# The last three expert blocks of a mixture of experts are summed by token on the chip, and the gather of the others runs under the last weights

## The chip, the cores and the metric

The kernel runs on one core of a Trainium2 chip. The metric is device time in microseconds (us), lower is better; one number stands for a whole execution of the program. Engines are named as the profile names them: PE is TensorE (matrix products and transposes), DVE is VectorE, ACT is ScalarE, POOL is GpSimd, SP is SyncE. SP, ACT and POOL issue DMAs; in the profile their queues are q1 (SP), q10 (ACT) and q0 (POOL).

## The reference, cut to what matters

One step of a trunk of two layers over 384 tokens of 1024 values in float32: 128 context tokens and 256 latent tokens. Each layer is a mixer (layer 0: two scans, GLA and RWKV; layer 1: latent and differential attention) and then a mixture of 16 experts, two per token, chosen within one of four groups. Both parts are modulated by vectors (shift, scale, gate) that are worked out from the conditioning.

```python
for li in range(DEPTH):
    mod = (jax.nn.silu(cond) @ w_mod[li] + b_mod[li])[:, None, :]
    sh1, sc1, g1, sh2, sc2, g2 = jnp.split(mod, 6, axis=-1)
    h = rms_norm(x, norm_g[li, 0]) * (1.0 + sc1) + sh1
    ...
    x = x + g1 * mix.astype(x.dtype)
    h = rms_norm(x, norm_g[li, 1]) * (1.0 + sc2) + sh2
    x = x + g2 * moe(h, moe_w_router, moe_b_router, moe_w_gate[li], moe_w_up[li], moe_w_down[li]).astype(x.dtype)
...
def moe(h, w_router, b_router, w_gate, w_up, w_down):
    ...
    gates = jnp.einsum('nk,nke->ne', top_w, jax.nn.one_hot(top_idx, N_EXPERTS, dtype=jnp.float32))
    hidden = jax.nn.silu(jnp.einsum('nd,edf->nef', t, w_gate)) * jnp.einsum('nd,edf->nef', t, w_up)
    out = jnp.einsum('nef,efd->nd', hidden * gates[..., None].astype(hidden.dtype), w_down)
```

## The kernel before

Tokens lie in three tiles of 128. A mixture starts with the route: VectorE ranks the experts by load and gives every chosen (token, expert) pair a row in a table in DRAM, `dispatched` (`Xd`); GpSimd scatters the tokens' rows there. The experts are then worked in order of load as 16 blocks: the first 6 hold up to 96 rows each, the other 10 up to 64. Pairs that don't fit would go to overflow blocks (`n_extra`, read from a table by every engine, which then branches); in this data there are none.

A block is three products against 2 MB of weights each (gate, up, down). SP loads the weights through six places on the chip and waits at each load until the place's last reader is done. GpSimd loads a block's rows from `dispatched`, TensorE transposes them (`rows_T`), multiplies gate and up (`gate_up`), transposes the hidden values (`hidden_T`) and multiplies down (`down`); ScalarE and VectorE copy accumulators between these steps (`rows_copy`, `silu`, `hidden`, `hidden_copy`, `out_copy`). ScalarE's `store` copies half of a block's result, waits for VectorE's half and stores both to `expert_out` (`Yd`) in DRAM with three DMAs. The engines run at a lag of about a block, in loops; the last blocks are written out singly.

After block 15's store has landed ScalarE signals `y_all`, and GpSimd issues six indirect gathers, for each token tile t its two rows per token from `expert_out`. ScalarE scales the first by its weight (`chosen`), and VectorE adds the second with its weight, multiplies by the gate and adds to x (`combine`).

In layer 0, the next layer's first products then need three modulation chunks (`mods_gap`: 2 MB of weights each, loaded by SP behind the last block's weights). `mod_rows` multiplies them on TensorE, `mod_row` copies the result on ScalarE, `mod_columns` turns it into columns on TensorE, `mod_chunk` adds the bias on VectorE. TensorE multiplies a chunk's rows ahead of the columns of the one before, and all of it stands ahead of the scaling on ScalarE. Then x is normalized by tile (`square`, `norm_rows`), transposed and modulated (`modulated`), and the next layer's input projection starts. Layer 1's mixture ends with the store of x.

Every operation is recorded by a helper, so in the profile most instructions of an engine carry one line: L691 all products on TensorE and L694 its transposes, L1549 ScalarE's functions, L2020 to L2033 VectorE's, L651 the gathers; the block loops' steps have lines of their own (L1810 to L1829, L2438 to L2456).

## Time and profile before

| what | value |
|---|---|
| time, median of 3 runs | 1537.16 us (1536.29 to 1537.21) |
| the profiled execution: time | 1537.25 us |
| the profiled execution: span from first to last instruction | 1535.1 us |
| mean granted TensorE clock | 0.928 |
| busy share of the span: PE, DVE, ACT, POOL | 87%, 34%, 22%, 11% |
| mean DMA rate | 231 GB/s |

The span is the time between the first and the last instruction; the execution's own time is 2.15 us longer. A busy share is a mean over stages with different limits: the mixtures' blocks (about 620 to 875 us and 1252 to 1508 us) are full of weight transfers, the mixers hardly move anything. Where a stage is bound is read from what ends last there.

### The profile page before, as it was taken

The numbers are of one execution on the slowest core, as the hardware profiler recorded it, in microseconds if no ns is written. First come the engines' busy times: TensorE is split into PE (matmuls) and PEld (weight loads), VectorE is DVE, ScalarE is ACT, GpSimd is POOL, SyncE is SP. The second block draws the span as 40 slices with busy tenths as digits, with TensorE's granted clock in tenths as the row PEclk, the third lists the DMA queues.
The fourth block names the chain that finished last, engine by engine and source line by source line (L and its number), as shares of the span: only waits on it lengthen the run. The fifth ranks groups of instructions, "written<-read, shape, count | busy, mean of one in ns | idle before, by whom it ended". The sixth has DMA issues, their size and how long they took to land.

```text
span 1535.1 us, 39002 instructions
## 1 busy us (share of the span) xinstructions
PE 1331.9 (87%) x16936; PEld 930.6 (61%) x16936; DVE 522.5 (34%) x1150; ACT 337.9 (22%) x671; POOL 164.0 (11%) x236
## 2 busy tenths in 40 slices
PE   5987899989999998999978669967999889998772
PEld 2446774458888657898545424544665679974441
DVE  1332452235446755011110043448455341111103
ACT  2232211133333113000100032433442310010001
POOL 2003320013433001000000021010000010000001
PEclk7998999999999998999999969989779899999996
DMA  9857426431111143999999972226214459999995
GB/s 394 313 189 227 150 90 230 155 118 51 58 58 58 57 174 152 346 368 393 388 398 398 426 288 100 76 92 232 110 55 165 175 200 342 396 387 400 397 419 199
DMA packets 41890, 354.05 MB, mean 231 GB/s; under 512 B 5675, under 2 KB 10619, under 8 KB 23440
## 3 DMA queue, kind: packets, MB, share of 16 engines
q1 hardware_dynamic: 21456, 302.11, 50.1%
q0 software_dynamic: 8480, 27.74, 5.3%
q10 hardware_dynamic: 11808, 22.03, 4.4%
q8 instruction: 119, 1.95, 0.5%
q14 instruction: 27, 0.22, 0.0%
HBM read 320.84 MB, written 31.01 MB: 229 GB/s over the span
## 4 chain that ended last, share of the span: by engine, by line
PE 70%; DMA 14%; issue 7%; DVE 5%; ACT 3%; SPq 0%; ACTq 0%; POOLq 0%; DVEq 0%; POOL 0%
PE PB L691 64%; DMA arena<-in_w_moe 7%; PE PB L694 6%; DMA ring<-in_w_moe 4%; DVE arena L2020 3%; ACT arena L1549 1%; DMA ring<-in_w_mix 1%; DMA ring<-in_w_mod 1%; DVE small L2033 1%; DMA expert_out<-arena 1%; DVE x L2020 0%; DVE arena L2027 0%; DMA arena<-expert_out,rows_i 0%; ACT L1549 0%; ACT ring L1549 0%
## 5 line engine op out<-in xcount | busy, mean ns | idle before, releaser
L691 PE MATMUL PB<-arena 64*64 64x64 f32 (+6 forms) x9852 | 510.8, 297 | 58.6 <-DMA arena<-in_w_moe 29.0
L691 PEld LDWEIGHTS PB<-arena 64*64 64x64 f32 (+3 forms) x9852 | 417.9, 133 | 146.4 <-issue 83.5
L691 PE MATMUL PB<-ring,hT 128*128 128x512 f32 (+1 forms) x720 | 312.5, 589 | 7.4 <-DVE hT L2023 3.6
L691 PEld LDWEIGHTS PB<-ring,hT 128*128 128x128 f32 x720 | 136.5, 193 | 166.4 <-issue 161.4
L691 PE MATMUL PB<-ring,arena 128*32 128x256 f32 (+2 forms) x3456 | 201.5, 389 | 27.3 <-DMA ring<-in_w_moe 24.6
L691 PEld LDWEIGHTS PB<-ring,arena 128*32 128x32 f32 x3456 | 149.1, 112 | 71.5 <-issue 22.6
L1549 ACT ACTIVATE arena<-PB 128x256 f32<-128x256 f32 (+3 forms) x217 | 106.6, 491 | 351.6 <-PE PB L691 297.8
L694 PE MATMUL PB<-cst,arena 128*128 128x128 f32 (+2 forms) x742 | 116.1, 298 | 45.9 <-ACT arena L1549 22.0
L694 PEld LDWEIGHTS PB<-cst,arena 128*128 128x128 f32 (+2 forms) x742 | 89.1, 156 | 90.8 <-issue 47.0
L2445 DVE TENSOR_TENSOR arena<-arena,PB 128x256 f32<-128x256 f32 (+1 forms) x32 | 15.1, 471 | 305.6 <-PE PB L691 292.4
L2020 DVE TENSOR_TENSOR arena<-arena,PB 128x256 f32<-128x256 f32 (+1 forms) x116 | 51.0, 440 | 91.2 <-PE PB L691 87.9
L543 POOL TENSOR_TENSOR arena<-arena,cst 128x256 f32<-128x256 f32 x72 | 48.9, 696 | 278.0 <-DVE arena L2020 241.1
L691 PE MATMUL PB<-ring,scT 128*32 128x512 f32 x384 | 59.6, 739 | 21.5 <-DMA ring<-in_w_mod 15.7
L2020 DVE TENSOR_TENSOR arena<-arena 128x512 f32<-128x512 f32 (+7 forms) x120 | 68.3, 569 | 10.5 <-ACT arena L1549 6.4
L2030 DVE COPY arena<-PB 128x512 f32<-128x512 f32 (+5 forms) x60 | 30.9, 515 | 102.2 <-PE PB L691 94.1
L1810 ACT ACTIVATE arena<-PB 128x384 f32<-128x384 f32 x32 | 15.7, 491 | 223.8 <-PE PB L694 152.9
L2456 DVE COPY arena<-PB 128x256 f32<-128x256 f32 (+1 forms) x32 | 15.2, 474 | 121.1 <-PE PB L691 121.1
L1816 ACT ACTIVATE arena<-PB 128x256 f32<-128x256 f32 (+1 forms) x32 | 13.6, 424 | 154.6 <-PE PB L691 154.6
L646 POOL DMA_DIRECT2D arena<-dispatched x20 | 10.2, 512 | 308.5 <-PE PB L694 308.5
L1823 ACT ACTIVATE arena<-PB 128x256 f32<-128x256 f32 (+1 forms) x32 | 13.6, 424 | 132.9 <-PE PB L691 132.9
L1549 ACT ACT_TABLE_LOAD x27 | 34.6, 1283 | 36.7 <-DVE small L2023 19.4
L1549 ACT ACTIVATE gate<-PB 128x512 f32<-128x512 f32 x40 | 23.9, 597 | 68.5 <-PE PB L691 68.0
(150 smaller groups left out, 933.7 us busy)
## 6 DMA issues: line engine op xcount, KB each, us to landing
arena<-in_w_moe SPq DMA_DIRECT2D x50, 2048.0 KB, 17.4
ring<-in_w_moe SPq DMA_DIRECT2D x46, 2048.0 KB, 15.6
ring<-in_w_mod SPq DMA_DIRECT2D x24, 2048.0 KB, 8.4
ring<-in_w_mix SPq DMA_DIRECT2D x22, 2048.0 KB, 8.3
dispatched<-gate ACTq DMA_DIRECT2D x1, 8320.0 KB, 40.7
arena<-dispatched POOLq DMA_DIRECT2D x20, 256.0 KB, 9.3
expert_out<-gate ACTq DMA_DIRECT2D x1, 3456.0 KB, 15.6
expert_out<-arena ACTq DMA_DIRECT2D x12, 288.0 KB, 8.8
```

Source lines behind the costliest of these rows:

```text
L543: nc.gpsimd.tensor_tensor(out, a, b, ALU.mult).then_inc(*tick("pool", *name))
L691: return nc.tensor.matmul(out, lhsT, rhs, start=start, stop=stop, **k)
L694: return nc.tensor.transpose(out, in_, ident[0:n, 0:n])
L1549: step(nc.scalar.activation(out, in_, f, **k), *name)
L1810: nc.scalar.activation(xT[:, b, 0:4 * CAP], PB[:, 0, 0:4 * CAP], ACT.Copy).then_inc(L["S"]["xT_a"], 1)
L1816: nc.scalar.activation(sil[:, b, 0:n], PB[:, 2 + b, 0:n], ACT.Silu).then_inc(L["S"]["silu"], 1)
L1823: nc.scalar.activation(yb[:, b, 0:n], PB[:, 6, 0:n], ACT.Copy).then_inc(L["S"]["y_a"], 1)
L2020: step(V.tensor_tensor(out, a, b, op), *name)
L2030: step(V.tensor_copy(out, a), *name)
L2033: step(V.tensor_reduce(out, a, AX.X, op), *name)
L2445: V.tensor_tensor(hid[:, b, 0:n], sil[:, b, 0:n], PB[:, 4 + b, 0:n], ALU.mult).then_inc(L["S"]["hid"], 1)
L2456: V.tensor_copy(yb[:, b, n:2 * n], PB[:, 7, 0:n]).then_inc(L["S"]["y_v"], 1)
```

## The change

The results of the three last blocks (`LAST` = 13, 14, 15) no longer go to DRAM. In the route VectorE builds for each of them a table by token (`slotsT`: the token's weight where its row's place matches, else 0; 24 operations a layer); TensorE transposes it (`spread_T`, nine transposes), ScalarE and VectorE copy it to `spread`, and TensorE multiplies it with the block's result (`combine`, six products of 64 rows a block, summed over the three blocks in six accumulator banks). Blocks 13 to 15 of a token read zeros in its gathered rows (two more blocks of zeros are stored at the start), so gather and sum can be added.

The gathers wait for the stores of blocks 11 and 12 alone, and for `extra_done`, which takes the place of `y_all`: the check for overflow blocks and its branch move on all engines to behind block 12. The gathers land in `hT` and `htok`. VectorE adds the gathered rows of tile 0 between the copies of blocks 13 and 14, the others after the sum of the tile before. In layer 0 ScalarE's scaling of the third tile (`chosen(l, 2)`) now stands ahead of the three `mod_row`, and TensorE works each modulation chunk to its end before the next. SP no longer waits for the gathers ahead of the next layer's input weights, nor for `y_all`.

```diff
-        yg = slots_x[:, 0:6 * D].rearrange("p (c d) -> p c d", c=6)
...
-        hots = [hot[:, 0, :, :], hot[:, 1, :, :], route_w[:, 1600:1600 + TILES * CAP].rearrange("p (t n) -> p t n", t=TILES)]
+        hots = [hot[:, 0, :, :], hot[:, 1, :, :], None]
+        spread = take(3 * NTOK).rearrange("p (c n) -> p c n", c=3)
+        hots[2] = spread[:, 0, 0:TILES * CAP].rearrange("p (t n) -> p t n", t=TILES)
+        slotsT = [route_w[:, a:a + NTOK].rearrange("p (t n) -> p t n", t=TILES) for a in (300, 684, 1536)]
+        yg = [hT[:, :].rearrange("p (t d) -> p t d", t=TILES), htok]
+        LAST = NE - 3
...
             experts(0)
-            sp.wait_ge(sem(f"combined{TILES - 1}"), 32)
             for item in stream[first + len(mods_gap):]:
...
-                pool.wait_ge(*when("y_all", l))
+                pool.wait_ge(*when("extra_done", l))
+                for c in (LAST - 2, LAST - 1):
+                    pool.wait_ge(*stores_of(L, y_st[c % 2], L["stores"][1][c % 2], None, c))
                 for t in range(TILES):
                     for ch in range(2):
                         pool.indirect_dma_start(
-                            yg[:, 3 * ch + t, :], None, Yd,
+                            yg[ch][:, t, :], None, Yd,
                             bass.IndirectOffsetOnAxis(ap=rows_i[:, 3 * ch + t:3 * ch + t + 1], axis=0))\
                             .then_inc(sem(f"combined{t}"), 16)
...
+            def spread_T(l):
+
+                pe.wait_ge(*when("slotsT", l))
+                for n, bank in enumerate((1, 2, 4)):
+                    for t in range(TILES):
+                        ins = tp(PB[:, bank, 128 * t:128 * t + 128], slotsT[n][:, t, :])
+                    ins.then_inc(*tick("pe", "spreadT", l, n))
+
+            def combine(L, l, c):
+
+                n, b = c - LAST, c % 2
+                pe.wait_ge(*when("tokens_of", l, n))
+                pe.wait_ge(*steps_of(L, "y_a", None, c))
+                pe.wait_ge(*steps_of(L, "y_v", None, c))
+                for t in range(TILES):
+                    for h in range(2):
+                        r = slice(64 * h, 64 * h + 64)
+                        ins = mm(PB[:, 2 * t + h, :], spread[r, n, 128 * t:128 * t + 128], yb[r, b, 0:512], n == 0, n == 2,
+                                 skip_group_check=True)
+                    ins.then_inc(*tick("pe", "combine", l, n, t))
...
                 n_extra = nc.tensor.value_load(xtab[0:1, 31:32], min_val=0, max_val=NX)
+                down(L, None, LAST - 1, 0, SMALL)
                 with pe.If(n_extra > 0):
...
+                rows_T(L, None, LAST + 1, 0)
+                hidden_T(L, None, LAST, 1, SMALL, 1)
+                gate_up(L, None, LAST + 1, 0, SMALL)
+                rows_T(L, None, LAST + 2, 1)
+                down(L, None, LAST, 1, SMALL)
+                hidden_T(L, None, LAST + 1, 0, SMALL, 1)
+                pe.wait_ge(*steps_of(L, "xT_v", None, LAST + 2))
+                spread_T(l)
+                gate_up(L, None, LAST + 2, 1, SMALL)
+                hidden_T(L, None, LAST + 2, 1, SMALL, 0)
+                pe.wait_ge(*steps_of(L, "hT_v", None, LAST + 2))
+                for n in range(3):
+                    pe.wait_ge(*when("tokens_of", l, n))
+                combine(L, l, LAST)
+                down(L, None, LAST + 1, 0, SMALL)
+                combine(L, l, LAST + 1)
+                down(L, None, LAST + 2, 1, SMALL)
+                combine(L, l, LAST + 2)
+                for t in range(TILES):
+                    for h in range(2):
+                        reader[2 * t + h] = ("sum", l, t)
                 if l == 0:
-                    for m, ln in enumerate(mods_gap + [None]):
-                        if ln:
-                            for h in range(2):
-                                mod_rows(*ln, h, 2 + m % 2)
-                        if m:
-                            mod_columns(*mods_gap[m - 1], 4 + (m - 1) % 2, (m - 1) % 2)
-                pe.wait_ge(*when("y_all", l))
+                    for m, ln in enumerate(mods_gap):
+                        for h in range(2):
+                            mod_rows(*ln, h, 6 + m % 2)
+                        mod_columns(*ln, 6 + m % 2, m % 2)
...
-                for n in (NE - 2, NE - 1):
-                    store(L, None, n, n % 2, slice(n * SMALL + FULL * GRP, (n + 1) * SMALL + FULL * GRP), SMALL)
                 n_extra = nc.scalar.value_load(xtab[0:1, 31:32], min_val=0, max_val=NX)
+                store(L, None, LAST - 1, 0, slice((LAST - 1) * SMALL + FULL * GRP, LAST * SMALL + FULL * GRP), SMALL)
                 with act.If(n_extra > 0):
...
-                fn(small[:, 254:255], small[:, 75:76], ACT.Copy, "y_all", l)
-                if l == 0:
-                    for m, ln in enumerate(mods_gap):
-                        mod_row(*ln, 2 + m % 2, m % 2)
+                    act.wait_ge(*stores_of(X, X["stores"][0][0], X["stores"][1][0], None, NX - 1))
+                fn(small[:, 254:255], small[:, 75:76], ACT.Copy, "extra_done", l)
+                rows_copy(L, None, LAST + 1, 0)
+                silu(L, None, LAST + 1, 0, SMALL)
+                rows_copy(L, None, LAST + 2, 1)
+                y_copy(L, l, LAST)
+                for n, bank in ((0, 1), (2, 4)):
+                    act.wait_ge(*when("spreadT", l, n))
+                    fn(spread[:, n, :], PB[:, bank, 0:NTOK], ACT.Copy, "tokens_of", l, n)
+                silu(L, None, LAST + 2, 1, SMALL)
+                chosen(l, 0)
+                y_copy(L, l, LAST + 1)
+                y_copy(L, l, LAST + 2)
+                chosen(l, 1)
+                if l:
...
+            def y_copy(L, l, c):
+
+                b = c % 2
+                act.wait_ge(*steps_of(L, "dn", None, c))
+                if c == LAST + 2:
+                    act.wait_ge(*when("combine", l, 0, TILES - 1))
+                else:
+                    act.wait_ge(*stores_of(L, y_st[b], L["stores"][1][b], None, c - 2))
+                nc.scalar.activation(yb[:, b, 0:256], PB[:, 6, 0:256], ACT.Copy).then_inc(L["S"]["y_a"], 1)
...
-                chosen(l, 0)
-                chosen(l, 1)
                 if l == 0:
                     square(1, 0, 0, "x_moe", 0, 0)
-                chosen(l, 2)
+                    chosen(l, 2)
+                    mod_row(*mods_gap[0], 6, 0)
+                    square(1, 0, 1, "x_moe", 0, 1)
+                    mod_row(*mods_gap[1], 7, 1)
+                    mod_row(*mods_gap[2], 6, 0)
                 end("act", f"moe{l}")
                 if l == 0:
+                    act.wait_ge(*when("mulA", 1, 0))
                     modulated(1, 0, (0,))
-                    for t in (1, 2):
-                        square(1, 0, t, "x_moe", 0, t)
-                        modulated(1, 0, (t,))
+                    square(1, 0, 2, "x_moe", 0, 2)
+                    modulated(1, 0, (1, 2))
...
+                for n in range(3):
+                    ts(key, rk, float(LAST + n), None, ALU.is_equal, None)
+                    tt(v16(c2[:, 0:48]), v16(picked), bc(key, 1, TILES), ALU.mult)
+                    red(c2[:, 48:51], v16(c2[:, 0:48]))
+                    tt(v16(c2[:, 0:48]), v16(gw), bc(key, 1, TILES), ALU.mult)
+                    red(c2[:, 51:54], v16(c2[:, 0:48]))
+                    for t in range(TILES):
+                        ts(slotsT[n][:, t, :].rearrange("p (a n) -> p a n", a=2), bc(M("slots")[:, 0:SMALL], 1, 2),
+                           c2[:, 48 + t:49 + t], c2[:, 51 + t:52 + t], ALU.is_equal, ALU.mult,
+                           *(("slotsT", l) if (n, t) == (2, TILES - 1) else ()))
...
+                    dve.wait_ge(*stores_of(X, X["stores"][0][0], X["stores"][1][0], None, NX - 1))
+                rows_copy(L, None, LAST + 1, 0)
+                hidden_copy(L, None, LAST, 1, SMALL)
+                hidden(L, None, LAST + 1, 0, SMALL)
+                rows_copy(L, None, LAST + 2, 1)
+                out_copy(L, None, LAST, 1, SMALL)
+                hidden_copy(L, None, LAST + 1, 0, SMALL)
+                dve.wait_ge(*when("spreadT", l, 1))
+                cp(spread[:, 1, :], PB[:, 2, 0:NTOK], "tokens_of", l, 1)
+                hidden(L, None, LAST + 2, 1, SMALL)
+                hidden_copy(L, None, LAST + 2, 1, SMALL)
+                combine_rows(l, 0)
+                out_copy(L, None, LAST + 1, 0, SMALL)
+                out_copy(L, None, LAST + 2, 1, SMALL, l)
+
+            def combine_rows(l, t):
                 dve.wait_ge(*when("chosen0", l, t))
                 dve.wait_ge(sem(f"combined{t}"), 32 * (l + 1))
                 dve.wait_ge(*when("gate", l, 1, 3))
-                y0, y1 = yg[:, t, :], yg[:, 3 + t, :]
-                stt(y0, y1, gatek[:, 3 + t:4 + t], y0, ALU.mult, ALU.add)
-                tt(y0, y0, gatev[:, 0 if t == 0 else 1, 1, :], ALU.mult)
-                tt(xv[:, t, :], xv[:, t, :], y0, ALU.add, "x_moe", l, t)
+                y0, y1 = yg[0][:, t, :], yg[1][:, t, :]
+                stt(y1, y1, gatek[:, 3 + t:4 + t], y0, ALU.mult, ALU.add)
+                if t == 0:
+                    tt(y1, y1, gatev[:, 0, 1, :], ALU.mult)
+                    tt(xv[:, t, :], xv[:, t, :], y1, ALU.add)
+
+            def combine(l, t):
+                y1 = yg[1][:, t, :]
+                if t:
+                    combine_rows(l, t)
+                dve.wait_ge(*when("combine", l, 2, t))
+                total = PB[:, 2 * t:2 * t + 2, :].rearrange("p b n -> p (b n)")
+                if t:
+                    tt(y1, y1, total, ALU.add, "sum", l, t)
+                    tt(y1, y1, gatev[:, 1, 1, :], ALU.mult)
+                else:
+                    tt(y1, total, gatev[:, 0, 1, :], ALU.mult, "sum", l, t)
+                tt(xv[:, t, :], xv[:, t, :], y1, ALU.add, "x_moe", l, t)
...
                         if t:
-                            modulated(1, 0, (t - 1,))
+                            mod_chunk(*mods_gap[t - 1], 5 + t)
+                        if t == 2:
+                            mod_chunk(*mods_gap[2], 6)
+                            modulated(1, 0, (0,))
                         norm_rows(1, 0, t, t)
                 if l == 0:
-                    modulated(1, 0, (2,))
+                    modulated(1, 0, (1, 2))
...
```

On the queue of GpSimd, at the end of layer 0's mixture, the kernel before has the last loads of block rows, the loop's end, the six gathers and then a load for layer 1:

```order
L646 ISA [waits blk_xT_p]
L646 DMA arena<-dispatched 64x1024
L643 REGISTER_ALU
L643 COMPARE_AND_BRANCH
L651 DMA arena<-expert_out,rows_i 128x1024 [waits act]
L651 DMA arena<-expert_out,rows_i 128x1024 x5
L521 DMA arena<-in_rows_odd 128x1088 [waits dve,act,pe]
```

In the changed kernel the same place reads:

```order
L655 ISA [waits blk_xT_p]
L655 DMA arena<-dispatched 64x1024
L652 REGISTER_ALU
L652 COMPARE_AND_BRANCH
L662 DMA hT<-expert_out,rows_i 128x1024 [waits y_stored0,y_stored1,act]
L662 DMA arena<-expert_out,rows_i 128x1024
L662 DMA hT<-expert_out,rows_i 128x1024
L662 DMA arena<-expert_out,rows_i 128x1024
L662 DMA hT<-expert_out,rows_i 128x1024
L662 DMA arena<-expert_out,rows_i 128x1024
L530 DMA arena<-in_rows_odd 128x1088 [waits dve,act,pe]
```

The gathers stand in the same place of the queue; what they wait for is now the stores of both parities (`y_stored0`, `y_stored1`) up to block 12, and their targets alternate between two tiles.

On ScalarE, from the signal to the first modulated tile of layer 1, the kernel before has (`gate<-PB` is a `mod_row`, `gatek` a `chosen`, `arena,small<-x` a `square`):

```order
L1549 ACTIVATE small<-small 128x1 [waits y_stored1,y_stored0]
L1549 ACTIVATE gate<-PB 128x512 [waits pe,act] x3
L1549 ACTIVATE arena<-arena,gatek 128x1024 [waits combined0,act]
L1549 ACTIVATE arena<-arena,gatek 128x1024 [waits combined1,act]
L1549 ACTIVATE arena,small<-x 128x1024 [waits dve,act]
L1549 ACT_TABLE_LOAD [waits dve]
L1549 ACTIVATE small<-small 128x1 [waits act]
L1549 ACTIVATE arena<-arena,gatek 128x1024 [waits combined2,act]
L1549 ACTIVATE hT<-PB,modT,mulA 128x128 [waits pe,act]
```

In the changed kernel, from the copy of block 15's result:

```order
L1941 ACTIVATE arena<-PB 128x256 [waits pe,blk_dn]
L1599 ACTIVATE hT<-hT,gatek 128x1024 [waits combined1]
L1599 ACTIVATE arena,small<-x 128x1024 [waits dve,act]
L1599 ACT_TABLE_LOAD [waits dve]
L1599 ACTIVATE small<-small 128x1 [waits act]
L1599 ACTIVATE hT<-hT,gatek 128x1024 [waits combined2,act]
L1599 ACTIVATE gate<-PB 128x512 [waits pe,act]
L1599 ACTIVATE arena,small<-x 128x1024 [waits dve,act]
L1599 ACTIVATE small<-small 128x1 [waits dve,act]
L1599 ACTIVATE gate<-PB 128x512 [waits pe,act] x2
L1599 ACTIVATE hT<-PB,modT,mulA 128x128 [waits pe,dve,act]
```

The three modulation copies stood together ahead of all scalings; now the first stands behind the last scaling, and the other two behind the second tile's square.

On TensorE, from the last blocks to the transposes of the next layer's first tile, the kernel before has (`ring,scT` is `mod_rows`, eight records for a chunk, and `cst,gate` is `mod_columns`, four):

```order
L1292 REGISTER_ALU
L1292 COMPARE_AND_BRANCH
L1288 UNCONDITIONAL_BRANCH
L691 MATMUL PB<-ring,scT 32x512 x16
L691 MATMUL PB<-cst,gate 128x2 x4
L691 MATMUL PB<-ring,scT 32x512 x8
L691 MATMUL PB<-cst,gate 128x2 x8
L694 MATMUL PB<-cst,arena 128x128 x8
```

In the changed kernel, from block 15's hidden transposes:

```order
L705 MATMUL PB<-cst,arena 128x128 x2
L702 MATMUL PB<-arena 128x512 x6
L702 MATMUL PB<-arena 32x256 x32
L702 MATMUL PB<-arena 128x512 x6
L702 MATMUL PB<-arena 32x256 x32
L702 MATMUL PB<-arena 128x512 x6
L702 MATMUL PB<-ring,scT 32x512 x8
L702 MATMUL PB<-cst,gate 128x2 x4
L702 MATMUL PB<-ring,scT 32x512 x8
L702 MATMUL PB<-cst,gate 128x2 x4
L702 MATMUL PB<-ring,scT 32x512 x8
L702 MATMUL PB<-cst,gate 128x2 x4
L705 MATMUL PB<-cst,arena 128x128 x8
```

The sums (six products of 512 columns each) stand between the last products, and the rows and columns of the three chunks, of which the first two chunks' rows were taken together before, now alternate.

## Rows read from the trace of the kernel before

**Rows 1.** Stretches: busy us by engine, granted clock, DMA share, GB/s.

```profile
856.00:887.00 31.00, 21.25 (x290) 11.06 (x290) 1.62 (x4) 1.15 (x3) 0.00 (x0) 0.89 0.93 390
...
880.00:888.00 8.00, 6.53 (x32) 1.38 (x32) 0.00 (x0) 0.00 (x0) 0.00 (x0) 0.59 0.60 246
888.00:894.00 6.00, 5.07 (x29) 2.13 (x30) 0.17 (x1) 1.77 (x4) 4.26 (x5) 0.72 0.57 190
```

**Rows 2.** Timeline of layer 0: start, us, engine, line, operation, [idle before <- releaser].

```profile
840.79 1.14 ACTq L1829 DMA_DIRECT2D expert_out<-arena  x2
...
871.27 3.66 PE L691 MATMUL PB<-arena 128*32 128x256 f32 x64 [0.95 <-DMA arena<-in_w_moe]
...
880.73 6.53 PE L691 MATMUL PB<-ring,scT 128*32 128x512 f32 x32 [5.80 <-issue]
...
888.93 1.05 PE L691 MATMUL PB<-cst,gate 128*128 128x2 f32 x8 [1.67 <-ACT gate L1549]
...
889.91 3.61 PE L691 MATMUL PB<-ring,scT 128*32 128x512 f32 x16
...
893.62 0.60 ACT L1549 ACTIVATE gate<-PB 128x512 f32<-128x512 f32 x1 [4.12 <-PE PB L691]
...
895.07 1.15 ACT L1549 ACTIVATE arena<-arena,gatek 128x1024 f32<-128x1024 f32 x1 [0.85 <-DMA arena<-expert_out,rows_i]
...
905.39 1.94 PE L694 MATMUL PB<-cst,arena 128*128 128x128 f32 x8 [9.99 <-ACT arena L1549]
...
907.43 1.93 ACT L1549 ACTIVATE hT<-PB,modT,mulA 128x128 f32<-128x128 f32 x4 [2.06 <-PE PB L694]
...
910.97 5.98 PE L691 MATMUL PB<-ring,hT 128*128 128x512 f32 x10 [3.64 <-DVE hT L2023]
```

**Rows 3.** Timeline of layer 1, from the last product on.

```profile
1504.77 3.66 PE L691 MATMUL PB<-arena 128*32 128x256 f32 x64 [0.96 <-DMA arena<-in_w_moe]
...
1519.39 1.15 ACT L1549 ACTIVATE arena<-arena,gatek 128x1024 f32<-128x1024 f32 x1 [6.86 <-DMA arena<-expert_out,rows_i]
1520.57 1.28 DVE L2027 SCALAR_TENSOR_TENSOR arena<-arena,gatek 128x1024 f32<-128x1024 f32 x1 [11.66 <-ACT arena L1549]
...
1530.83 1.23 DVE L2020 TENSOR_TENSOR x<-x,arena 128x1024 f32<-128x1024 f32 x1
```

**Rows 4.** Timeline of VectorE at the end of layer 0's route.

```profile
609.71 0.93 DVE L2024 TENSOR_SCALAR arena<-arena 128x96 f32<-128x96 f32 x3
618.12 0.55 DVE L2445 TENSOR_TENSOR arena<-arena,PB 128x384 f32<-128x384 f32 x1 [7.48 <-PE PB L691]
```

**Rows 5.** VectorE's instructions by form: count | busy us, mean ns | idle before.

```profile
L2020 DVE TENSOR_TENSOR arena<-arena 128x48 f32<-128x48 f32 x20 | 4.2, 208 | 0.7
```

**Rows 6.** Timeline of TensorE, products of 64 rows in the even mixer.

```profile
72.55 1.13 PE L691 MATMUL PB<-arena,cst 64*128 64x512 f32 x4
73.51 1.02 PE L691 MATMUL PB<-arena 64*128 64x512 f32 x4
```

**Rows 7.** DMA issues of the whole span: count, KB each, median us to landing.

```profile
expert_out<-arena ACTq DMA_DIRECT2D x40, 64.0 KB, 12.0
```

**Rows 8.** Queues in 855.6 to 887: packets, MB, share.

```profile
q1 hardware_dynamic: 796, 11.49, 85.9%
```

**Rows 9.** Queues in 1488.8 to 1505.

```profile
q1 hardware_dynamic: 381, 5.44, 78.6%
```

**Rows 10.** Queues in 1457.2 to 1460.6, beside a block's rows.

```profile
q1 hardware_dynamic: 56, 0.82, 76.8%
q0 software_dynamic: 61, 0.25, 20.3%
```

**Rows 11.** Queues in 1488 to 1491.4.

```profile
q1 hardware_dynamic: 95, 1.38, 95.0%
```

**Rows 12.** Queues in 622 to 626, beside the scatter of rows.

```profile
q1 hardware_dynamic: 92, 1.51, 87.8%
q0 software_dynamic: 93, 0.32, 20.0%
```

96 lines of the change are left out of this document (47 added, 49 removed).

## Prediction

> **What bounds the kernel now.** I read the windows first, to see which engine is full in the stretch that the change touches, then the timelines of the two places where a mixture of experts ends, then the DMA queues of short stretches around them. While blocks run, the transfers are full and TensorE is not: in 856 to 887 us DMA is 0.93 busy at 390 GB/s and PE works 21.25 of 31 us [rows 1]. What TensorE waits for there is weights: the last block's second product starts 0.95 us late on a weight load [rows 2]. So a block's work is not the bound, its 6 MB of weights are.
>
> Where the blocks end, the chain is another. In layer 1 the last product begins at 1504.77 and ends at 1508.4; then come the copy out of the accumulator, the store and its landing, the gathers (ScalarE starts on the first at 1519.39), a scaling, and nine VectorE operations from 1520.57 to 1532.06; the output's store ends the span at 1535.1 [rows 3]. That makes 12.1 us from the last product to the first operation that adds tokens. In layer 0 the same chain runs beside other work: three modulation chunks are multiplied from 880.73 on, and the next layer's first product starts at 910.97 [rows 2].
>
> **Route.** The slots of three blocks by token cost 24 new VectorE operations: nine on 64 to 128 columns, priced by the one-hot row (0.93 us for three) [rows 4], fifteen on at most 48 columns at 0.21 us [rows 5], so 2.8 + 3.2 + some gaps = 6.0 to 7.0 us. They stand behind that row, where VectorE then idles 7.48 us in layer 0 for TensorE [rows 4]. I take nothing; without this cover, or with a longer operation, it would be up to 2 us a layer.
>
> **TensorE's additions.** Nine transposes (about 1 us by the eight of 905.39 at half clock, 1.94 us [rows 2]) and three sums. A sum is six products of 64 rows, two of which can run in the two halves of the array; the trace shows each f32 product as two records. Such pairs stand 0.96 us apart in the trace of before [rows 6]; one after another would be about 1.7. So a sum is 2.9 us, at most 5.1. The sums of blocks 13 and 14 lie among products that wait for weights; only the first third of the last sum, 1 us, is on the path of layer 1.
>
> **The gather beside the weights.** This is the large term. Before, it ran alone. Now its six transfers (768 rows of 4 KB, 3.15 MB) are issued once block 12 is stored: the store is issued at 840.79, the small stores' median landing is 12.0 us [rows 2, 7], so 853 to 854, and rows flow from about 855.6; in layer 1 from about 1488.8. From 855.6 the weight queue still has 796 packets, 11.49 MB, and in layer 1 381 packets, 5.44 MB, ahead of it [rows 8, 9]. What do 4 KB rows on another queue take from it? A block's own rows are the nearest case: in 3.4 us q0 moved 61 packets and q1 56, 0.25 and 0.82 MB [rows 10], where q1 alone moves 1.38 MB in the same time [rows 11]. Packet for packet the queues take turns, and 0.25 MB of rows displaced 0.56 MB of weights. 768 rows then displace 768/61 x 0.56 = 7.05 MB, or 17.4 us at 405 GB/s, where by bytes alone it would be 7.8 us.
>
> The other bound is the scatter at 622 to 626: 93 packets, 0.32 MB, beside 92 packets and 1.51 MB of weights, 378 GB/s kept for weights [rows 12]. There rows cost less than their bytes. It writes to DRAM and reads SBUF, the other direction; the gather has the direction of the block's rows, so I take the row of 1457 us. The Trainium skill, "DMA: Bandwidth & Descriptors", "Why small descriptors are slow (HBM only)", speaks for the small price: a fixed three cycles on each packet, which I work out as 3 in 131, some 2%, for a 4 KB one. By that the gather would cost its bytes and the time would come out below before's; it is the first rival below, and the row at 1457 us disagrees with it.
>
> **Layer 0.** Rows at 18 a microsecond (61 in 3.4 us) need 42.7 us, to 898; weights at 241 GB/s (0.82 MB in 3.4 us) would take 11.49 MB to 903. Both queues have about as many packets and end together; I take the third tile's gather as landed at 902. By bytes it is 855.6 + 14.64 MB at 390 to 405 GB/s, 892 to 893. Before, the modulation products were through when ScalarE took up the first gather at 895.07 [rows 2]. Now ScalarE has the scaling of the third tile ahead of its modulation copies, and TensorE takes the chunks strictly one after another: rows, ScalarE's copy, columns, next rows. Nothing overlaps, so from 902: scaling 1.15, copy 0.65, columns 1.05 (the first chunk's rows are done), then twice rows 3.45, copy 0.65, columns 1.05, then tile 0's transposes 1.94 (the modulation's last VectorE operations lie under them) and its copies 1.93 [rows 2]. The sum is 1.15 + 1.70 + 10.30 + 3.87 = 17.0, with semaphore steps 17.5. The row prices (3.61 us for one chunk, 6.53 for two) were taken at a granted clock of 0.59 to 0.72 [rows 1]; at full clock the sum would be about 11.5, but the engine has been waiting, so I take the rows. The next layer's first product then starts at 919.5 and not at 910.97: **+8.5 us**. All later work hangs on it. The loads of that product's weights no longer wait for the gather, but before they were there in time, so this brings nothing. Bounds: from -1.5 (gather at 892, 17.5 behind it) to +13 (gather at 906.5).
>
> **Layer 1.** Removed are the 12.1 us. In their place: the copy, 0.45, a third of a sum, 1.0, and ten VectorE operations in place of nine, 12.5 against 11.5. If nothing else moved, 9.7 us would be gained. But the weights are late by what the gather displaces while they run. Before, 5.44 MB at 405 GB/s from 1488.8 were in by 1502.2, and the last product began 2.5 us later, at 1504.77 [rows 3, 9]. At 241 GB/s they are in by 1511.4, and it begins at 1513.9: 9.1 of the 9.7 us are gone. It has no room ahead of it either: VectorE's copy of block 14 now stands behind the addition of the first tile's gathered rows. Those (256 rows at 18 a microsecond from 1488.8, 14.2 us, and the same 2.5) are seen at 1505.5; with scaling 1.15 and three operations of about 1.25 VectorE is free at 1510.4, and block 14's sum, which waits for the copy, ends at 1513.8 on TensorE. So the path is 1513.9 + 3.66 + 0.45 + 1.0 + 12.5 = 1531.5, where it was 1532.06 [rows 3]. With half a microsecond of semaphore steps that is **nothing**, bounds -4.5 (by bytes: 381 rows of 4 KB beside as many packets are 1.56 MB, 3.9 us) and +2.
>
> **Sum.** 1537.25 + 8.5 + 0 = 1545.8. The profiled execution took 1537.25 us (span 1535.1, 2.15 around it), 0.09 over the median of 1537.16, so no correction.
>
> **Rivals.** *Only bytes count* (the other side). If rows cost what they weigh, the gather is in at 892 and the weights of layer 1 are 4 us late. In layer 0 the order of the modulations then costs nothing, since their own loads come later than the gather; 909.5 in place of 910.97 is -1.5; in layer 1 -4.5. That is about 1531. The scatter speaks for it [rows 12], the block rows against [rows 10]; it decides below a gather that lands at 893.5, from where layer 0 is no longer slower. Chance 0.13.
>
> *A middle price.* Halfway between scatter and block rows, the gather displaces 1.5 times its bytes: 11.49 + 4.7 MB at 405 GB/s are 40 us, it lands at 895.6, layer 0 costs 2 us and layer 1 saves 2: about 1537, up to 1541 with the gather at 898. Chance 0.12.
>
> *TensorE's branch.* The check for overflow blocks now stands between blocks 12 and 14. Before, TensorE stood 5.80 us behind it with no other releaser [rows 2]; now it would stand there with a block's work queued behind, in both layers, its weight places come free later, and so do loads. I count it as hidden under the late weights. Where it isn't, or where the gather gets only 15 rows a microsecond and lands at 907, the time is 1552 to 1557. Chance 0.13.
>
> **How the numbers follow.** The forecast has 0.62, from 1541 to 1552. The range leaves out the first rival and the end of the third: 1536 to 1556. A measurement of this kernel tells 0.2%, 3.1 us, from no change: faster is the first rival, 0.13; same is most of the middle one, 0.09; slower the rest, 0.78.
>
> **What the profile of after would show.** Gathers issued near 854.5 and 1488, while q1 has weights, and in such stretches q1 at 240 to 270 GB/s. The third scaling of layer 0 at 900 to 904, then TensorE's modulation rows, each idle ahead of it released by ScalarE's copy; the next layer's first product at 918 to 921. In layer 1 the last product at 1512 to 1516, VectorE's last operation between 1530 and 1534. I am wrong if q1 keeps 330 GB/s or more beside the gather, if the third scaling comes before 894, if the three chunks take under 10 us behind it, or if TensorE stands over 3 us behind block 12 and later work moves with it.

## The result, and the profile after

The changed kernel takes 1543.84 us in the median of 20 runs (1534.77 to 1549.29), the kernel before 1533.24 us in the median of 20 runs taken with them (1523.03 to 1539.98). The ratio is 1.008, with a 95% interval of 1.0062 to 1.0097: slower by 9.5 to 14.9 us. The forecast was 8.5 us slower. Its time, its sign and its range held; by which way the time was lost is another matter, and most of what follows is about that.

The profiled execution took 1549.29 us (span 1547.4), that of before 1537.25; both are long ones of their kind. So I compare two stretches in each trace and not whole spans: from ScalarE's issue of block 12's store to the first product of the next layer (layer 0), and to the last addition to x (layer 1). Each kernel was profiled twice (all in us):

| kernel | layer 0: store, next product, stretch | layer 1: store, last addition, stretch |
|---|---|---|
| before | 840.15, 910.97, 70.8 | 1474.28, 1532.06, 57.8 |
| before, again | 835.89, 906.02, 70.1 | 1469.01, 1525.26, 56.3 |
| changed | 840.96, 916.89, 75.9 | 1483.34, 1544.40, 61.1 |
| changed, again | 833.14, 908.71, 75.6 | 1470.45, 1534.61, 64.2 |

Layer 0 loses 5.3 us in the mean of both and layer 1 5.6: 10.9 of the 9.5 to 14.9. The rest of the program is the same code but for the route, and its stages differ between executions of one kernel by up to 8 us (the store of layer 0 at 840.96 and 833.14, from the same code).

The timeline of layer 0 after (start, us, engine, line, operation, idle before and its releaser):

```profile
836.73 3.66 PE L702 MATMUL PB<-arena 128*32 128x256 f32 x64 [1.47 <-DMA arena<-in_w_moe]
...
840.96 0.50 ACTq L1876 DMA_DIRECT2D expert_out<-arena  x1
...
845.27 1.51 PE L705 MATMUL PB<-cst,arena 96*128 96x96 f32 x8 [4.88 <-issue]
...
856.12 1.01 POOL L662 DMA_INDIRECT hT<-expert_out,rows_i  x1 [33.16 <-DMA expert_out<-arena]
...
857.78 3.23 PE L702 MATMUL PB<-arena 128*32 128x256 f32 x47
...
864.64 1.11 PE L702 MATMUL PB<-arena 128*32 128x256 f32 x7 [0.78 <-issue]
...
874.62 1.15 ACT L1599 ACTIVATE hT<-hT,gatek 128x1024 f32<-128x1024 f32 x1 [2.26 <-DMA arena<-expert_out,rows_i]
...
884.11 6.44 PE L702 MATMUL PB<-arena 64*128 64x512 f32 x76 [0.69 <-DVE arena L2538]
...
893.61 1.22 DVE L2089 TENSOR_TENSOR x<-x,arena 128x1024 f32<-128x1024 f32 x1
...
894.93 1.06 ACT L1599 ACTIVATE arena<-x 128x1024 f32<-128x1024 f32 x1 [2.90 <-DVE x L2089]
...
897.95 1.15 ACT L1599 ACTIVATE hT<-hT,gatek 128x1024 f32<-128x1024 f32 x1
...
899.87 1.83 PE L702 MATMUL PB<-cst,gate 128*128 128x2 f32 x8 [3.99 <-ACT gate L1599]
...
910.78 1.23 DVE L2089 TENSOR_TENSOR x<-x,arena 128x1024 f32<-128x1024 f32 x1
912.04 0.37 DVE L2089 TENSOR_TENSOR modT<-PB,cols 128x8 f32<-128x8 f32 x2
...
916.89 7.42 PE L702 MATMUL PB<-ring,hT 128*128 128x512 f32 x10 [2.40 <-ACT hT L1599]
```

Read from the top: block 12's product ends at 840.39; TensorE then stands 4.88 us for nothing that the trace shows, behind the branch. The gathers go out at 856.12. Block 13's last product, 64 records, begins at 857.78 and ends at 865.75: 8.0 us for what took 3.66 at block 12, in pieces with 0.78 us of "issue" between them. The row of 884.11 is block 14's sum (12 records) and block 15's product (64) in one. Ahead of none of these does TensorE wait for weights; before, the last product did [rows 2]. From the end of block 12's product to the end of the last one it is 50.2 us, and was 35.6 (839.3 to 874.9). The last product ends at 890.55; VectorE adds tile 0's sum to x until 894.83, ScalarE squares that tile (894.93), and only behind the square, at 897.95, scales the third tile, without waiting for a DMA; 18.9 us on, the next layer starts. VectorE adds until 912.01 and only then reads the last chunks.

The DMA queues after, in 860.4 to 866 and in 866 to 876, while the gather runs (packets, MB, share of 16 engines; the gather's queue q0 moves a single packet before 860.4):

```profile
DMA packets 336, 2.30 MB, mean 410 GB/s; under 512 B 30, under 2 KB 30, under 8 KB 251
q1 hardware_dynamic: 98, 1.38, 58.2%
q0 software_dynamic: 237, 0.91, 40.2%
...
DMA packets 631, 4.22 MB, mean 422 GB/s; under 512 B 76, under 2 KB 76, under 8 KB 473
q1 hardware_dynamic: 179, 2.57, 60.7%
q0 software_dynamic: 451, 1.63, 40.7%
```

The sum is 410 and 422 GB/s, no less than q1's 405 alone [rows 11]. Weights keep 246 and 257 GB/s, near the forecast's 241, and lose what the rows weigh. But the rows come at 163 GB/s, where the forecast had 74 (0.25 MB in 3.4 us), so most of them are through by 876 (0.44 MB follow until 886, 0.17 until 895, none later).

The timeline of layer 1 after:

```profile
1483.34 0.49 ACTq L1876 DMA_DIRECT2D expert_out<-arena  x1
...
1487.61 1.51 PE L705 MATMUL PB<-cst,arena 96*128 96x96 f32 x8 [4.85 <-issue]
...
1499.03 1.01 POOL L662 DMA_INDIRECT hT<-expert_out,rows_i  x1 [36.63 <-DMA expert_out<-arena]
...
1514.91 1.15 ACT L1599 ACTIVATE hT<-hT,gatek 128x1024 f32<-128x1024 f32 x1 [3.17 <-DMA arena<-expert_out,rows_i]
...
1523.49 6.44 PE L702 MATMUL PB<-arena 64*128 64x512 f32 x76 [0.69 <-DVE arena L2538]
...
1531.73 1.23 DVE L2089 TENSOR_TENSOR arena<-PB,gate 128x1024 f32<-128x1024 f32 x1 [1.31 <-PE PB L702]
...
1543.17 1.23 DVE L2089 TENSOR_TENSOR x<-x,arena 128x1024 f32<-128x1024 f32 x1
```

The tail itself is short, as meant: 1.8 us from the last product's end at 1529.93 to VectorE's first operation, where it was 12.1 [rows 3]. But the product ends 47.1 us behind block 12's, and ended 35.0 behind it before (in the second profiles 50.3 and 33.5).

### The profile page after: what moved, and what is told of

Read it like the earlier page. It is cut to its first block, busy times and chain, and to the rows that moved or that the text cites. A ratio compares the mean times of both kernels' runs of the same rounds, so it can differ in the third digit from the quotient of the medians.

```text
span 1547.4 us, 39151 instructions
## 1 busy us (share of the span) xinstructions
PE 1362.2 (88%) x17026; PEld 941.5 (61%) x17026; DVE 546.4 (35%) x1208; ACT 339.5 (22%) x675; POOL 163.8 (11%) x236
## 4 chain that ended last, share of the span: by engine, by line
PE 74%; DMA 13%; DVE 6%; issue 4%; ACT 3%; DVEq 0%; ACTq 0%
PE PB L702 68%; DMA arena<-in_w_moe 11%; PE PB L705 6%; DVE arena L2089 3%; DMA ring<-in_w_mod 2%; ACT arena L1599 1%; DVE small L2102 1%; DVE x L2089 1%; DVE arena L2096 0%; ACT hT L1599 0%; ACT L1599 0%; DVE arena L2093 0%; DVE hT L2092 0%; DVE arena L2099 0%; ACT ring L1599 0%
## 5 line engine op out<-in xcount | busy, mean ns | idle before, releaser
L702 PE MATMUL PB<-arena 64*64 64x64 f32 (+7 forms) x9924 | 528.7, 299 | 56.9 <-DMA arena<-in_w_moe 20.8
L702 PEld LDWEIGHTS PB<-arena 64*64 64x64 f32 (+3 forms) x9924 | 423.0, 133 | 157.0 <-issue 93.7
L702 PE MATMUL PB<-ring,arena 128*32 128x256 f32 (+2 forms) x3456 | 205.9, 394 | 23.0 <-DMA ring<-in_w_moe 19.8
L705 PE MATMUL PB<-cst,arena 128*128 128x128 f32 (+2 forms) x760 | 119.6, 299 | 48.1 <-issue 10.9
L2524 DVE TENSOR_TENSOR arena<-arena,PB 128x256 f32<-128x256 f32 (+1 forms) x32 | 15.1, 471 | 288.9 <-PE PB L702 252.8
L2089 DVE TENSOR_TENSOR arena<-arena,PB 128x256 f32<-128x256 f32 (+2 forms) x120 | 55.9, 466 | 87.7 <-PE PB L702 83.8
L2089 DVE TENSOR_TENSOR arena<-arena 128x512 f32<-128x512 f32 (+6 forms) x132 | 70.6, 534 | 10.9 <-ACT arena L1599 6.4
L2099 DVE COPY arena<-PB 128x512 f32<-128x512 f32 (+6 forms) x62 | 32.0, 516 | 103.9 <-PE PB L702 95.4
L2538 DVE COPY arena<-PB 128x256 f32<-128x256 f32 (+1 forms) x32 | 15.2, 474 | 131.6 <-PE PB L702 123.9
L1866 ACT ACTIVATE arena<-PB 128x256 f32<-128x256 f32 (+1 forms) x32 | 13.6, 424 | 158.4 <-PE PB L702 150.0
L702 PE MATMUL PB<-arena,cst 128*128 128x512 f32 (+1 forms) x80 | 36.8, 654 | 2.8 <-ACT arena L1599 2.7
```

The source lines that it names most:

```text
L702: return nc.tensor.matmul(out, lhsT, rhs, start=start, stop=stop, **k)
L705: return nc.tensor.transpose(out, in_, ident[0:n, 0:n])
L1866: nc.scalar.activation(sil[:, b, 0:n], PB[:, 2 + b, 0:n], ACT.Silu).then_inc(L["S"]["silu"], 1)
L2089: step(V.tensor_tensor(out, a, b, op), *name)
L2099: step(V.tensor_copy(out, a), *name)
L2524: V.tensor_tensor(hid[:, b, 0:n], sil[:, b, 0:n], PB[:, 4 + b, 0:n], ALU.mult).then_inc(L["S"]["hid"], 1)
```

## The experiments

Theories: the forecast's (the gather displaces weights, and in layer 0 the chunks' chain sets the start); TensorE's own path (branch, instruction gaps, sums, copies); VectorE's tail; and the gather's landing. The diffs are against the changed kernel. Where an expectation counts from the end of block 12's product, its figures are 0.5 to 0.9 us over those from the issue of the store, which the tables have.

**e1, without the gathers.**

```diff
-                for t in range(TILES):
-                    for ch in range(2):
-                        pool.indirect_dma_start(
...
-                act.wait_ge(sem(f"combined{t}"), 32 * (l + 1))
...
-                dve.wait_ge(sem(f"combined{t}"), 32 * (l + 1))
```

> The changed kernel without its twelve gathers (rows left in the targets are added in their place). In the changed kernel's profile TensorE waits for no weight behind block 12; the last product ends 50.2 us behind block 12's in layer 0 and 47.1 us in layer 1. Gather displaces weights (the forecast's theory): without it the weights come 9 us earlier and the last product ends about 42 us and 39 us behind, the time falls by 9 to 17 us. TensorE's own path (branch, instruction gaps, sums, copies): the last product ends at most 4 us earlier in each layer, from the gaps that stand where the gather runs; the time falls by 0 to 8 us.

Its time, 1849.94 us, can't be used: without the rows layer 1 routes other tokens, and 27 more weight loads are issued (123 for 96), those of nine overflow blocks. Layer 0 is the same up to its end. There the last product ends 45.6 us behind block 12's (50.2 with the gather), the next start comes 71.4 us behind the store (907.6 and 836.25). That is 4.6 us, a little over the 4 of the second theory, and not 8 to 9.

**e7, the gathers behind block 15's product.**

```diff
+                pool.wait_ge(*steps_of(L, "dn", None, LAST + 2))
...
-                combine_rows(l, 0)
                 out_copy(L, None, LAST + 1, 0, SMALL)
                 out_copy(L, None, LAST + 2, 1, SMALL, l)
+                combine_rows(l, 0)
...
-                chosen(l, 0)
                 y_copy(L, l, LAST + 1)
                 y_copy(L, l, LAST + 2)
+                chosen(l, 0)
```

> The changed kernel with the gathers issued behind block 15's product, so that no weight moves beside them; the copies of blocks 14 and 15 stand ahead of the first scaling and addition. Gather displaces weights (the forecast's theory): the last product ends 8 us or more earlier in each layer, 42 and 39 us behind block 12, and the time falls by 0 to 5 us. TensorE's own path: it ends 3 to 5 us earlier in each layer (no instruction gaps beside the gather), layer 0's next start moves by at most 2 us, layer 1 ends 3 to 6 us later, since the gather's 6.6 us and four operations a tile lie behind the product; the time rises by 2 to 8 us.

Ratio to before 1.0193 (1.0138 to 1.0247). The last products end 45.7 and 44.8 us behind block 12's. The stretches grow to 86.7 and 69.2: by 10.8 and 8.1 us, where 2 at most and 3 to 6 were expected; in layer 0 the third scaling and all three chunks now stand behind the whole gather. The timeline of TensorE in layer 0 of this kernel:

```profile
859.64 3.66 PE L703 MATMUL PB<-arena 128*32 128x256 f32 x64
...
908.81 1.84 PE L703 MATMUL PB<-cst,gate 128*128 128x2 f32 x8 [16.59 <-ACT gate L1600]
```

Block 13's product is whole again, 3.66 us. So the gather does cost TensorE something beside it, 4.3 us, as gaps between instructions; as displaced weights it costs nothing that TensorE waits for. And the overlap is worth more than it costs.

**e8, without layer 1's gathers.** Layer 0 is whole, so the routes are the same; what lies in the targets is added in layer 1, and nothing waits for a landing there.

```diff
+                if l:
+                    return
                 for t in range(TILES):
                     for ch in range(2):
                         pool.indirect_dma_start(
```

> The changed kernel without layer 1's gathers (what lies in their targets is added; layer 0 is whole, so the routes are the same). In the changed kernel layer 1's last product ends 47.1 us behind block 12 and its last addition 61.6. Gather displaces weights: 38 to 39 and 52 to 54, the time falls by 8 to 10 us. TensorE's own path, on which the gather only holds up instructions: 42 to 44 and 57 to 59, the time falls by 3 to 5 us.

The last product of layer 1 ends 44.6 us behind block 12's and the stretch from the store is 58.5 (61.1 and 64.2 with the gather). TensorE's path again, with the gather's part in it at 2.6 us or, by the second profile of the changed kernel, 5.7. The ratio is 1.0075 (1.0047 to 1.0103), too near the changed kernel's to show 3 us. (Layer 0's stretch, with the same code, was 79.7 in this profile; two of the three chunks took 3.64 us there, for one in the first profile of the changed kernel. So that end is not always as steady as the first table has it.)

**e2, without the branch.** Left out is the work for overflow blocks, of which this data has none.

```diff
-                with pe.If(n_extra > 0):
-                    X = extra_loop[l]
...
```

(the same on ScalarE, VectorE and SyncE)

> The changed kernel without the check for overflow blocks and its branch on all engines (this data has none). TensorE's own path: the stalls of 4.88 and 4.85 us behind block 12 go, rows are transposed at once, the last product ends 44 to 46 us behind block 12's in layer 0 (50.2 with the branch) and 41 to 43 in layer 1 (47.1); the time falls by 8 to 11 us. Gather displaces weights: the weights are late anyway, TensorE waits for them instead, and the time falls by at most 2 us.

Missed: the ratio is 1.0107 (1.0068 to 1.0146). The stall is gone, the last product ends 47.5 us behind block 12's in layer 0 and 47.8 in layer 1, the stretches are 73.5 and 61.7, and another wait stands in the stall's place, in the timeline of TensorE in layer 0:

```profile
873.02 6.44 PE L688 MATMUL PB<-arena 64*128 64x512 f32 x76 [0.52 <-DVE arena L2494]
881.98 8.10 PE L688 MATMUL PB<-arena 64*128 64x512 f32 x76 [2.53 <-DVE arena L2503]
```

L2503 is VectorE's copy of block 14, which stands behind the addition of tile 0's gathered rows, and ScalarE waited 7.99 us for these. The forecast had put this wait into layer 1; with the branch it is hidden, TensorE being just as late by itself.

**e9, the branch two blocks earlier.** Blocks 11 and 12 are written out on all engines; TensorE's part:

```diff
-                with pe.Fori(FULL // 2, half - 2) as i:
+                with pe.Fori(FULL // 2, half - 3) as i:
...
-                down(L, None, LAST - 1, 0, SMALL)
+                down(L, None, LAST - 3, 0, SMALL)
...
+                for c in range(LAST - 2, LAST + 1):
+                    rows_T(L, None, c + 1, (c + 1) % 2)
+                    if c > LAST - 2:
+                        down(L, None, c - 1, (c - 1) % 2, SMALL)
+                    hidden_T(L, None, c, c % 2, SMALL, 1)
+                    gate_up(L, None, c + 1, (c + 1) % 2, SMALL)
```

> The changed kernel with only the check for overflow blocks moved from behind block 12 to behind block 10. If TensorE's stall behind the branch is a cost of its own: the last product ends 4 to 6 us earlier behind block 12, layer 1's last addition 57 to 58 us behind the store of block 12 (61.1 now), layer 0's next start 73 to 74 (75.9 now), 4 to 7 us less than the changed kernel in all. If the landing of the gather is next behind it: at most 2 us less, with TensorE waiting for VectorE's copy of block 14 instead.

Ratio 1.0077 (1.0057 to 1.0097), the changed kernel's own. The stretches are 74.2 and 60.6; TensorE makes up part of the stall (more on it at e6), ends the last product 4.3 us earlier in layer 0 (45.9 behind block 12) and 0.5 in layer 1, having waited 3.28 and 2.59 us for the same copy. The second theory, as in e2.

**e3, the chunks ahead.** TensorE multiplies all three chunks before their columns, ScalarE copies them ahead of the third scaling, in other accumulator banks. TensorE's part:

```diff
                     for m, ln in enumerate(mods_gap):
                         for h in range(2):
-                            mod_rows(*ln, h, 6 + m % 2)
-                        mod_columns(*ln, 6 + m % 2, m % 2)
+                            mod_rows(*ln, h, (0, 1, 6)[m])
+                    for m, ln in enumerate(mods_gap):
+                        mod_columns(*ln, (7, 0, 1)[m], m % 2)
```

> The changed kernel with the modulation chunks of layer 0 as before the change: TensorE multiplies all three ahead of the columns, ScalarE copies them ahead of the third scaling. The forecast's theory (the chain of chunks, one after another behind the third scaling, sets the next layer's start): the first product comes 6 to 9 us earlier, at 68 to 70 us behind block 12 where it was 76.5; so does the end. VectorE's theory (its six operations for tiles 1 and 2 run until 912.0 and free the tile that the modulated values go to): the start moves by at most 2 us.

Ratio 1.0091 (1.006 to 1.0122), layer 0's stretch 76.5. TensorE is through with the chunks at 901.8, transposes the first tile and then waits, by its timeline:

```profile
901.64 1.07 PE L705 MATMUL PB<-cst,arena 128*128 128x128 f32 x8
917.57 6.35 PE L702 MATMUL PB<-ring,hT 128*128 128x512 f32 x10 [14.86 <-ACT hT L1600]
```

The modulated values go to the tile in which the gathered rows lie, so they can't be written until VectorE has added tile 2's. The chain that I forecast is there, and taking it away alone brings nothing.

**e4, the rows of tiles 1 and 2 early.** VectorE's part:

```diff
                 combine_rows(l, 0)
+                combine_rows(l, 1)
                 out_copy(L, None, LAST + 1, 0, SMALL)
+                combine_rows(l, 2)
                 out_copy(L, None, LAST + 2, 1, SMALL, l)
```

> The changed kernel with the gathered rows of tiles 1 and 2 scaled and added on ScalarE and VectorE between the copies of blocks 14 and 15, where they stood behind the last sum. VectorE's theory: behind the last sum six operations of 1.23 us remain of ten, layer 1 ends 4.9 us earlier (56 to 57 us behind block 12, where it was 61.6), layer 0's next start comes 2 to 5 us earlier, the time falls by 7 to 10 us. The gather is late (the forecast's theory): rows of tile 2 land after block 15's product, its copy waits for them, the last sum is later by 3 us or more and the gain is gone.

Ratio 1.0096 (1.0058 to 1.0133). Layer 1 was 58.7, shorter by 2 to 5 us; layer 0 was 86.5, since there the second tile's rows come later than block 14's product, whose copy now stands behind them. TensorE's timeline, layer 0:

```profile
886.10 7.90 PE L702 MATMUL PB<-arena 64*128 64x512 f32 x76 [10.30 <-DVE arena L2536]
```

Each theory was right in one layer.

**e5, both ends fitted; e6, and the branch early; e10, and the copies first.** e5 takes e3 together with the rows early, but never in front of the copy of block 14 and, in layer 0, with the modulated values of tile 0 ahead of tile 2's sum. e6 adds the edit of e9. In e10 VectorE copies block 14 before it adds any row; this diff is against e6, and only its part between the copies:

```diff
-                combine_rows(l, 0)
-                combine_add(l, 0)
                 out_copy(L, None, LAST + 1, 0, SMALL)
-                combine_rows(l, 1)
-                if l:
-                    combine_add(l, 1)
-                    combine_rows(l, 2)
-                    combine_gate(l, 2)
+                for t in range(1 + l):
+                    combine_rows(l, t)
+                    combine_add(l, t)
                 out_copy(L, None, LAST + 2, 1, SMALL, l)
```

(`combine_rows` is here the weighted sum alone, `combine_gate` and `combine_x`, together `combine_add`, the other two operations.)

> The changed kernel with both ends reordered at once: modulation chunks multiplied ahead of their columns, gathered rows of tiles 1 and 2 added where VectorE waits for block 15's product (in layer 0 only the first of three operations of tile 1), the copies of block 14 never behind a late gather, and in layer 0 the modulated values of tile 0 ahead of tile 2's sum. Three limits that end together (chunks, VectorE's tail, the landing of the third gather at 55 us behind block 12): with the first two gone the next layer's first product comes 64 to 67 us behind block 12 (76.5 in the changed kernel, 71.7 before), layer 1 ends 57 to 59 us behind block 12 (61.6 and 58.6); the time is 5 to 9 us below the kernel before. If instead the gather is what sets both ends: 72 us or more and 61 or more, and no gain on the changed kernel over 4 us.

> The kernel of e5 with the check for overflow blocks behind block 10 in place of block 12 (blocks 11 and 12 written out). If TensorE's stall of 4.9 us is made up while it waits for weights at blocks 11 to 13, the last product of layer 1 ends 40 to 43 us behind block 12 (47.1 in the changed kernel), layer 1 ends 52 to 55 us behind it, layer 0's next start stays at 62 to 66 (chunks and third gather land where they did); 3 to 6 us less than e5. If the stall is not made up (places come free later, loads later), it is within 1.5 us of e5.

> The kernel of e6 with VectorE's copies of blocks 14 and 15 ahead of the gathered rows (layer 1: rows of tiles 0 and 1 between them; layer 0: of tile 0 between them, tile 1 behind), so that TensorE never waits for a gather. In e6 TensorE waited 3.96 us (layer 0) and 2.78 us (layer 1) for the copy of block 14, which stood behind the first tile's rows. If the gather's first tile is what is left on TensorE's path: those waits go, layer 0's next start comes 60 to 62 us behind the store of block 12 (64.1 in e6), layer 1's last addition 53 to 55 (55.0), the time 2 to 5 us under e6 and 3 to 7 us under the kernel before. If the third gather and the chunks set layer 0's start by themselves: 63 to 65, and the same time as e6.

| kernel | layer 0, stretch | layer 1, stretch | ratio to before |
|---|---|---|---|
| e5 | 64.9 | 59.5 | 1.0007 (0.998 to 1.0033) |
| e6 | 64.1 | 55.0 | 0.9997 (0.9966 to 1.0028) |
| e10 | 65.9 | 55.1 | 0.9985 (0.9962 to 1.0009) |

e5 gives back all that layer 0 lost and 5 us more. That its stretches hit the expected ones (59.5 a little over) and its time did not, says that two stretches of one profile bound the time to a few us only. e6 and e10 shorten layer 1 by 4.5 us again; in e6 layer 1's last product ended 46 us behind block 12, not 40 to 43, with 2.78 us of waiting for the copy of block 14 in it. In e6, e9 and e10 some of the branch's price also lies ahead of the stretch: from the first product of the blocks of 64 rows to the store of block 12 they take 124.7 us (layer 0) and 123.9 us (layer 1) in the mean, the other profiles 122.3 and 122.4. By these few profiles I estimate that about 2 us a layer are moved and not saved, and so the shorter stretches of e6 and e10 overstate what they gain.

In e10 TensorE's waits for the copy of block 14 are gone, and the start of layer 0 came no earlier than in e6: the third tile's gathered rows come last, as the second theory of e10 had it. ScalarE waits 6.18 us for them, while the third chunk's weights, for which TensorE waits too, are multiplied by 897.55. From the timeline of e10, layer 0:

```profile
877.90 6.44 PE L708 MATMUL PB<-arena 64*128 64x512 f32 x76 [0.64 <-ACT arena L1956]
...
894.08 3.47 PE L708 MATMUL PB<-ring,scT 128*32 128x512 f32 x16 [2.63 <-DMA ring<-in_w_mod]
...
899.89 1.15 ACT L1609 ACTIVATE hT<-hT,gatek 128x1024 f32<-128x1024 f32 x1 [6.18 <-DMA arena<-expert_out,rows_i]
```

None of the three is faster than the kernel before by what its interval can tell; e10 comes nearest.

**The two kernels again.**

> The kernel before, profiled a second time, to see how much a stage varies between executions. In the first profile layer 0's next start came 70.8 us behind the issue of block 12's store and layer 1's last addition 57.8. If the two ends are steady they come within 2 us of that, and the differences between executions lie in the mixers. If one of them comes shorter by 3 us or more, the first profile showed the kernel before with a long end, and what the changed kernel loses there is larger than two profiles showed.

> The changed kernel, profiled a second time: 75.9 and 61.1 us in the first profile for the same two stretches. Steady ends: within 2 us.

Their stretches stand in the first table: the ends are steady to 0.7 us in layer 0; layer 1's end moved by 1.5 us before and by 3.1 after, more than I expected of the latter. In the second profile of the changed kernel block 13's product takes 8.3 us in layer 1, and 4.4 in the first.

## Why the prediction was right in sum and wrong in its largest term

- **Price of the gather.** This step failed: "0.25 MB of rows displaced 0.56 MB of weights". The transfers kept 410 and 422 GB/s beside the gather, so its rows cost what they weigh, as in *Only bytes count*. The weights' rate was forecast well (241; 246 and 257 GB/s), the rows' rate was not (74; 163). The nearest case, [rows 10], was read rightly but is another case: beside other blocks' rows, too, the sum was low in the kernel before, here in 1440 to 1445.

```profile
DMA packets 170, 1.58 MB, mean 315 GB/s; under 512 B 25, under 2 KB 25, under 8 KB 90
q1 hardware_dynamic: 89, 1.31, 81.8%
q0 software_dynamic: 80, 0.26, 16.1%
```

A block's rows displace more than their bytes there; the gather's rows do not, nor do the queues take turns beside them packet for packet (237 to 98). What sets the two apart, no run shows. The Trainium skill, "DMA: Bandwidth & Descriptors", "Why small descriptors are slow (HBM only)", states a fixed overhead of about three cycles on each packet, little for 4 KB; the gather's trace agrees, at 410 and 422 GB/s. Beside the block rows, at 315, more than that is lost.

- **The third gather in layer 0.** Forecast as landed at 902 and as what the third scaling waits for. It was in by 895, and the scaling at 897.95 waited for no DMA: it stood behind tile 0's square, and that behind the last product, which ended at 890.55. So TensorE's path set this time too; the term is 4 us off and its releaser was another.
- **The chain of chunks.** Forecast 17.5 us from the scaling on; 18.9 measured (897.95 to 916.89). The size held, but e3 shows that it didn't set the start alone: VectorE's operations end at the same time, and the tile that both need ties them together. The forecast named no such limit.
- **Layer 0, +8.5.** Measured +5.3, by the two terms above.
- **Layer 1, nothing.** Measured +5.6. "At 241 GB/s they are in by 1511.4" failed with the price: TensorE waited for no weight behind block 12. In its place stands TensorE's own path, 12 us longer (35.0 to 47.1). By rows of the first profile: the stall of 4.85; the transposes and gate and up products behind it slow, 1.51 for 0.88 and 8.2 to 9.0 for the 7.1 that e2 shows in layer 1 without a stall; gaps beside the gather, 2.6 by e8 (47.1 to 44.6; in layer 0 4.6 by e1); two sums of 2.78 (6.44 less 3.66); some waits of 0.5 to 0.7 for copies; less the weight waits that are gone.
- **The sums**, forecast at 2.9 us each, took 2.78. But the forecast laid those of blocks 13 and 14 "among products that wait for weights"; no product did, and both were on the path. The route's 24 operations showed no cost that can be told from the spread.
- **TensorE's branch.** I gave this rival 0.13 and called its stall hidden under late weights. It was not hidden, for there were no late weights; but e2 and e9 show that taking it away gains nothing either, as the first tile's gathered rows, VectorE's addition and the copy of block 14 come next, as I had them in layer 1. That part of the mechanism was right. Of the four signs by which the forecast said it would be wrong, this one came: TensorE stood 4.88 us behind block 12, and later work moved with it. The other three did not (q1 at 246 and 257 GB/s, the third scaling at 897.95, 18.9 us for the chunks), although the price of the gather was wrong all the same.

So the sign came from a real cause, that the end of a mixture has more limits than the store and the gather that were taken away, and the size by luck, from errors that cancelled: 8.5 + 0 forecast, 5.3 + 5.6 measured.

## What to carry to other kernels

Where work is moved under transfers, ask whether the engine that waits for them stays behind them: here TensorE's path behind block 12 grew by 14.6 us in layer 0 (35.6 to 50.2), and the weights that were the bound were there in time. When single edits to the new critical stretch each bring nothing, as e2, e3, e4 and e9 did, look for limits that end together and change them at once (e5). Start the measured stretch ahead of everything that an edit moves, or it counts as saved what only went elsewhere (e6). And carry a rate of contention only to transfers of the same kind: beside a block's rows the queues moved 315 GB/s in all, beside the gather's 410 to 422.

## What the runs showed of the hardware

A taken branch on TensorE cost 4.8 to 5.5 us behind a block in the profiles of the changed kernel and of its variants (before, 5.80 [rows 2]); e2, without it, has no such stall. Transfers were full in it; these are the queues in the first stall, 840.39 to 845.27:

```profile
DMA packets 149, 2.00 MB, mean 409 GB/s; under 512 B 14, under 2 KB 14, under 8 KB 29
q1 hardware_dynamic: 132, 1.93, 94.1%
q8 instruction: 2, 0.03, 2.8%
```

The queue that the profile calls "instruction" moved two packets in the stall, and none in the 12 us before it (828 to 840.39). The Trainium skill, "Runtime: NRT & Kernel Launch", "Instruction fetch mechanics", says that a taken branch to a target outside the window of fetched instructions waits for a DMA to bring it; the trace agrees, by these two packets and by a wait that has no releaser but "issue". The same section calls the cost of going on from one block of straight code to the next mostly hidden; the trace of e7 agrees, where such a packet falls into block 13's product and it takes 3.66 us all the same.

Beside the gather the product of block 13 took 8.0 us in pieces, and 3.66 without it, in e1, e7 and e8. So the gaps come with the gather. That they are instructions which come late behind the rows is not shown: in layer 0 of the changed kernel one instruction packet falls into the 8.0 us, as one does into the 3.66 us of e7, and from 868.20 on products ran whole again while the rows still came at 163 GB/s.
